# A hybrid decoder step: pipelined heads of the linear attention, key-row transposes inside two weight units, fourteen more pieces in the search stage

## The chip, the cores and the metric

One core of one Trainium2 chip runs the whole kernel. Its engines are TensorE (PE in the profile, with its weight loads as PEld), VectorE (DVE), ScalarE (ACT), GpSimd (POOL) and SyncE (SP), which here only issues DMAs. The metric is the device time of one execution in microseconds.

## What is computed

One inference step of a one-layer decoder: 1024 prompt rows behind 16 learned meta rows, and 64 rows of eight samples, 1104 rows in all, 1024 wide. All share one input projection `h @ w_in`, which is then split in twelve parts. From these follow two branches that a gate merges:

```python
# A) sparse attention: a lightning indexer picks the 256 best keys of each query
s = einsum('bqhd,bld->bqhl', qi, ki) * IDX_DIM ** -0.5
sc = einsum('bqhl,bqh->bql', relu(s), wi * IDX_HEADS ** -0.5)       # causal
_, idx = top_k(sc, topk);  att = gathered_attention(q, k[idx], v[idx], idx <= pos)
# B) gated linear attention, four heads of 128 keys and 256 values, chunks of 64
b = cumsum(loga, axis=2);  q_d = q * exp(b);  k_d = k * exp(-b)
attn = where(causal, q_d @ k_d.T, 0);  o_intra = attn @ v
u = (k * exp(b_last - b)).T @ v
s_next = exp(b_last) * s + u;  o = o_intra + q_d @ s
# merge and feed-forward
gla = rmsnorm(o) * silu(og)
merged = gates0 * (att @ w_proj_attn) + gates1 * (gla @ w_proj_gla)
h = LN(alpha * h + merged @ w_out);  h = LN(alpha * h + relu(h @ w_up) ** 2 @ w_down)
```

with `loga = log_sigmoid(a1 @ w_gla_a2 + b) / 16`. The samples also attend to 2048 cached rows each, through a page table, and have a recurrent state of their own. Results are the outputs, the new keys, values and index keys, and the states of the linear attention.

## The kernel before

**Weights and pieces.** The weights come as 73 units of 128 x 2048 float32 (1 MB). SP loads one (`load_unit`) into one of two buffers `raw`; GpSimd splits it in a high and a low half (`split`, lines 441 to 446: one tiny operation that waits for its turn, a cast, four subtractions of 512 columns; it counts `w_split`). Each product then takes three matmuls, high by high, high by low and low by high. Units 0 to 3 give index keys and index queries, 4 to 11 queries, keys and values of the other parts, 12 to 20 the parts wanted with rows on partitions (natural), 21 to 28 the gates, 29 to 32 the attention's projection (`U_PA`), 33 to 36 the one of the linear attention, and so on. From unit 4 to 28 the work of PE is cut in 177 pieces (`fill(f)`) of 24 matmuls, wide ones with 368 columns (f below 48 and from 129) and natural ones with 256. ACT copies each result out of its bank and issues its store (`fill_out`, line 1575).

**Stages** are parted by `barrier(eng, n)`, which all four engines and SP pass together. Where the pieces are done is a table of constants: nine under the index scores (`F_IDX`), up to 111 in the search stage (`F_EARLY`), six behind barrier 2 ahead of the attention (`F_START`), one per head (16) in the first attention block, 14 in the blocks between, 16 in the last, 14 in the attention of the samples.

```python
F_IDX = 9
F_EARLY = F_V + 7 * NT
F_START = F_EARLY + 6
```

**Index stage.** Behind units 2 and 3 PE transposes the keys (`kT3`, in nine tiles of rows, three each, line 932) to rows; DVE copies each (lines 1984 to 1986) once SP's store of the copy two before has landed. Then PE makes the index scores (lines 981 and 982) from `kiS` and the high and low halves of the queries, which SP loads (`load_qi`), ACT rounds (`qhi`) and DVE subtracts (`qlo`, line 1989).

**Search stage.** DVE finds the cut between the 256th and the next score by bisection. Each step counts with one pass over the scores (line 2025). PE does pieces.

**Behind barrier 2** SP copies the keys twice into `pP` (`dup_keys`), ACT copies them to `kS`, DVE subtracts the low half (lines 2097 to 2100), and then the attention runs over 9 blocks of rows by 16 heads. ACT takes the exponentials (line 1656).

**Linear attention (stage 5).** For each head, PE does two pieces of the attention's projection (`project`, lines 1225 to 1227), the logits of the head's gates (three matmuls into banks 0 to 2), four more pieces, and then the recurrence over ten tiles: tile 0 the meta rows, 1 to 8 two chunks of 64 rows each, 9 the samples. In a tile, `intra(n + 1)` makes the scores and transposes the keys of the next tile (lines 1255 to 1260), then come the state updates (line 1302), the products within a chunk (1313) and those with the state (1317). In the meantime DVE and ACT make ready the head's decays: logits to `zz`, exp, log, a running sum, three more exponentials (1741 to 1749). They have only one set of buffers `gq`, `gk`, `kd` and `dec`; so a head begins when the one before has been finished by DVE (`ga_head`). The pieces are multiplied into `gst` by DVE (`pa_gated`, line 2270), where the sigmoids of the gates stand: rows 2h and 2h + 1 (of eight) for the pieces of head h. ACT takes the sigmoids (`sigmoid`, line 1730) behind a head for the next. SP stores a head's two rows after tile 0 and loads the next two after tile 3.

```python
for h in range(GH):
    project(h, 0)
    project(h, 1)
    ...
    for q in range(2, 6):
        project(h, q)
    pe.wait_ge(ga_ready, h + 1)
```

SP loads the units of the next projection, `load_unit(U_PG + h, ...)`, after tile 0 of head h.

## Time and profile before

| | us |
|---|---|
| median of 3 runs (2740.43 to 2749.62) | 2747.19 |
| the profiled execution | 2743.32 |
| its span | 2741.6 |
| normalization and units 0 to 3 | 141.7 |
| to the first index score | 22.7 |
| index scores and search, to barrier 2 | 503.1 |
| to the first attention score | 25.0 |
| attention | 694.7 |
| linear attention | 259.5 |
| merge, output projection, feed-forward | 1094.9 |

The parts of the span were read from the timeline of the slowest core; the profiled execution's own time exceeds its span by 1.7 us. PE is busy for 2480.1 us (90% of the span), DVE 1345.9, GpSimd 747.9, ACT 690.5. Times in the rows are microseconds from the start of the span. A busy matmul overlaps with the next, so what one costs is read from the distance of two starts.

### The profile page before, as it was taken

How to read it: one execution, taken by the hardware profiler on the slowest of the kernel's cores; microseconds unless marked ns; L12 is line 12 of the kernel's file. 1: busy time of each engine (PE TensorE's matmuls, PEld its weight loads, DVE VectorE, ACT ScalarE, POOL GpSimd, SP SyncE). 2: the span in 40 equal slices, each digit the busy share in tenths (PEclk: the TensorE clock that was granted, in tenths of full speed). 3: DMA queues.
4: the chain of work that ended last, by engine and by line, in shares of the span. 5: the costliest groups of instructions: out<-in, count | busy, mean ns of one | idle time of the engine just before them, and what ended most of it. 6: DMA issues, size and time to landing. Idle time of an engine off the chain costs nothing.

```text
span 2741.6 us, 43071 instructions
## 1 busy us (share of the span) xinstructions
PE 2480.1 (90%) x16835; PEld 2187.5 (80%) x16835; DVE 1345.9 (49%) x2739; ACT 690.5 (25%) x1197; POOL 747.9 (27%) x578
## 2 busy tenths in 40 slices
PE   5968999995989998989889884999999999999996
PEld 5958889995878887867666664999989898898984
DVE  5147999997377775234444445324221322213227
ACT  3134121111335554122233333102201111011111
POOL 4311222321210100334411110326533334334343
PEclk9979999998999999999979995999999999999998
DMA  4242321322321110166644435240101111011101
GB/s 174 100 113 55 96 95 62 112 82 65 113 75 50 54 41 20 63 218 210 219 157 135 135 115 185 97 161 32 47 31 46 46 46 44 33 46 46 46 31 65
DMA packets 147848, 244.08 MB, mean 89 GB/s; under 512 B 42561, under 2 KB 115426, under 8 KB 138338
## 3 DMA queue, kind: packets, MB, share of 16 engines
q1 hardware_dynamic: 114082, 178.86, 20.0%
q0 software_dynamic: 9216, 33.56, 3.5%
q10 hardware_dynamic: 24384, 29.40, 3.0%
q8 instruction: 110, 1.80, 0.3%
q14 instruction: 56, 0.46, 0.1%
HBM read 180.01 MB, written 59.08 MB: 87 GB/s over the span
## 4 chain that ended last, share of the span: by engine, by line
PE 64%; DVE 21%; issue 5%; ACT 2%; DMA 2%; DVEq 2%; SPq 1%; POOL 1%; POOLq 0%; ACTq 0%; PEldq 0%
DVE masks L2025 7%; PE ps L1426 5%; PE ps L1427 5%; PE ps L1425 5%; PE ps L1406 4%; PE ps L1405 4%; PE ps L1407 4%; DVE maskS L2025 3%; PE ps L965 3%; PE ps L1092 3%; PE ps L966 3%; PE ps L967 3%; PE ps L1074 2%; PE ps L856 2%; PE ps L857 2%
## 5 line engine op out<-in xcount | busy, mean ns | idle before, releaser
L441 POOL TENSOR_TENSOR pool_go<-pool_go 128x1 f32<-128x1 f32 x71 | 17.3, 243 | 1622.0 <-PE ps L967 638.1
L2461 DVE TENSOR_TENSOR res<-res,ps 128x512 f32<-128x512 f32 (+1 forms) x270 | 184.8, 687 | 516.6 <-PE ps L1427 516.6
L446 POOL TENSOR_TENSOR w_lo<-raw,w_hi 128x512 fp32r<-128x512 f32 x284 | 374.0, 1348 | 20.5 <-issue 11.0
L965 PE MATMUL ps<-xt_hi,w_hi 128*128 128x368 f32 x768 | 259.9, 338 | 4.5 <-ACT kT L1575 4.4
L966 PE MATMUL ps<-xt_lo,w_hi 128*128 128x368 f32 x768 | 255.2, 332 | 0.0
L967 PE MATMUL ps<-xt_hi,w_lo 128*128 128x368 f32 x768 | 254.2, 331 | 0.0
L1406 PE MATMUL ps<-m_lo,w_hi 128*128 128x368 f32 x720 | 237.9, 330 | 0.0
L1407 PE MATMUL ps<-m_hi,w_lo 128*128 128x368 f32 x720 | 237.4, 330 | 0.0
L1405 PE MATMUL ps<-m_hi,w_hi 128*128 128x368 f32 x720 | 237.3, 330 | 0.0
L1425 PE MATMUL ps<-w_hi,a_hi 128*128 128x512 f32 (+1 forms) x576 | 227.1, 394 | 8.5 <-DVE res L2461 8.5
L1427 PE MATMUL ps<-w_lo,a_hi 128*128 128x512 f32 (+1 forms) x576 | 227.2, 394 | 0.0
L1426 PE MATMUL ps<-w_hi,a_lo 128*128 128x512 f32 (+1 forms) x576 | 226.9, 394 | 0.0
L957 PE MATMUL ps<-w_hi,xt_hi 128*128 128x256 f32 (+1 forms) x648 | 184.3, 284 | 30.7 <-DVEq L400 27.8
L2025 DVE TENSOR_SCALAR_CACHE_REDUCE masks<-isc,take 128x272 bf16<-128x272 f32 (+6 forms) x231 | 191.3, 893 | 3.2
L1575 ACT ACTIVATE kT<-ps 128x368 f32<-128x368 f32 (+1 forms) x168 | 73.4, 437 | 465.5 <-PE ps L967 269.6
L1817 ACT ACTIVATE rl<-ps 128x1104 f32<-128x1104 f32 x32 | 35.1, 1096 | 614.3 <-PE ps L1407 606.7
L958 PE MATMUL ps<-w_hi,xt_lo 128*128 128x256 f32 (+1 forms) x648 | 183.4, 283 | 0.0
L959 PE MATMUL ps<-w_lo,xt_hi 128*128 128x256 f32 (+1 forms) x648 | 183.3, 283 | 0.0
L965 PEld LDWEIGHTS ps<-xt_hi,w_hi 128*128 128x128 f32 x768 | 145.7, 190 | 19.3 <-issue 15.6
L957 PEld LDWEIGHTS ps<-w_hi,xt_hi 128*128 128x128 f32 (+1 forms) x648 | 120.6, 186 | 32.9 <-DVEq L400 28.1
L966 PEld LDWEIGHTS ps<-xt_lo,w_hi 128*128 128x128 f32 x768 | 145.4, 189 | 0.4 <-issue 0.2
L967 PEld LDWEIGHTS ps<-xt_hi,w_lo 128*128 128x128 f32 x768 | 145.4, 189 | 0.0
(345 smaller groups left out, 5880.0 us busy)
## 6 DMA issues: line engine op xcount, KB each, us to landing
raw<-w_stream SPq DMA_DIRECT2D x73, 1024.0 KB, 4.9
qT_d<-kT ACTq DMA_DIRECT2D x48, 184.0 KB, 1.9
gate_d<-kT ACTq DMA_DIRECT2D x48, 184.0 KB, 1.9
gst<-gate_d SPq DMA_DIRECT2D x16, 552.0 KB, 4.7
gvog_d<-kT ACTq DMA_DIRECT2D x64, 128.0 KB, 1.9
qraw<-qT_d SPq DMA_DIRECT2D x64, 128.0 KB, 3.0
part_d<-gst SPq DMA_DIRECT2D x8, 552.0 KB, 3.4
pst<-part_d SPq DMA_DIRECT2D x8, 552.0 KB, 5.9
```

Of the source, the lines that this page charges most:

```text
L446: last = pool.tensor_tensor(w_lo[:, s, part], raw[:, s, part], w_hi[:, s, part].bitcast(F32), ALU.subtract)
L957: pe.matmul(out, xt_hi[:, k, cols], w_hi[:, s, w], start=k == 0, stop=False)
L965: pe.matmul(out, hi, xt_hi[:, k, cols], start=k == 0, stop=False)
L966: pe.matmul(out, hi, xt_lo[:, k, cols], start=False, stop=False)
L967: last = pe.matmul(out, lo, xt_hi[:, k, cols], start=False, stop=k == KC - 1)
L1405: pe.matmul(out, hi, m_hi[:, k, cols], start=k == 0, stop=False)
L1406: pe.matmul(out, hi, m_lo[:, k, cols], start=False, stop=False)
L1407: last = pe.matmul(out, lo, m_hi[:, k, cols], start=False, stop=k == KC - 1)
L1425: pe.matmul(out, a_hi[:, a, k, cols], w_hi[:, s, w], start=k == 0, stop=False)
L1426: pe.matmul(out, a_lo[:, a, k, cols], w_hi[:, s, w], start=False, stop=False)
L1427: last = pe.matmul(out, a_hi[:, a, k, cols], w_lo[:, s, w], start=False, stop=k == 1)
L2025: dve.tensor_scalar(m, x, take[:r, j:j + 1].bitcast(F32), None, compare, ALU.add, accum_out=cnt[:r, j:j + 1])
```

## The change

Three things are changed at once.

First, in the linear attention the buffers of a head are doubled (`gq1`, `gk1`, `kd1`, `dec` with two rows, `zd` beside `zz`), and the heads run as a pipeline. Six pieces of projection stand ahead of head 0, as before. The other 18 are cut in steps of three matmuls and dealt out over the tiles (`PA_SHARE`: 5, 5, 4 and 4 in heads 0 to 3), between the products within a chunk and those with the state. The logits of head h + 1 are made in tiles 0 to 2 of head h, in the two banks of the pieces, and its decays are prepared by ACT and DVE between the tiles. The scores of a tile have one bank instead of two. Gates are loaded row by row, each once the row two before has been stored; the sigmoids of rows 2 and 3 stand ahead of the head loop, the others inside tiles. The last unit load of the stage goes out at its end.

Second, `keys_natural` sets the key transposes inside units 2 and 3, each behind a piece. Three pieces (`F_PRE`) stand ahead of the index scores. DVE's subtraction for `kiS` comes behind its copies of the transposed keys, and SP's loads of the index queries for blocks 1 and 2 behind the stores of these.

Third, `F_EARLY` goes from 111 to 125, and the work on `kS` moves to before barrier 2: SP's copies, ACT's high halves between pieces 93 and 102, and the low halves, which GpSimd makes between the splits of units 17, 18 and 19. `F_START` goes from 117 to 127: two pieces are left ahead of the attention, and four between its first and last block.

```diff
+F_PRE = 3
+F_IDX = F_PRE + 9
+F_EARLY = F_V + 8 * NT + 5
...
+PA_SHARE = (6, 5, 5, 4, 4)
...
+def pa_steps(h, n):
+    total = KC * PA_SHARE[h + 1]
+    return total * (n + 1) // 10 if h == GH - 1 else total * max(n - 1, 0) // 8
+def pa_tile(p):
+    if p < PA_SHARE[0]:
+        return -1
+    h = next(h for h in range(GH) if p < pa_first(h + 1))
+    return 10 * h + next(n for n in range(10) if pa_steps(h, n) >= KC * (p + 1 - pa_first(h)))
```

```diff
+            def keys_lo(n):
+                pool.wait_ge(ks_hi, n + 2)
+                pool.tensor_tensor(kS[HD:P, n, 0:TP], pP[HD:P, n % 2, 0:TP], kS[HD:P, n, 0:TP].bitcast(F32),
+                                   ALU.subtract).then_inc(ks_ok, 1)
+            split_units(2, 18)
+            split(0, 16 * 9 + 16, 17)
+            pool.wait_ge(w_split, 19)
+            keys_lo(0)
+            keys_lo(1)
+            pool.wait_ge(ks_ok, 3)
+            split(1, 16 * 9 + 16, 18)
+            pool.wait_ge(w_split, 20)
+            keys_lo(2)
+            keys_lo(3)
+            pool.wait_ge(ks_ok, 5)
+            split_units(20, U_PA - 1)
...
-            load_unit(5, 1, 4)
-            sp.wait_ge(st_out[0], 32)
-            sp.wait_ge(st_out[1], 32)
-            load_qi(1)
-            load_qi(2)
             for t in range(NT):
+                if t == 2:
+                    load_unit(5, 1, 4)
...
+            sp.wait_ge(st_out[0], 32)
+            sp.wait_ge(st_out[1], 32)
+            load_qi(1)
+            load_qi(2)
...
+            load_units(15, 19)
+            sp.wait_ge(c_ks_free, 1)
             for n in range(NKV):
                 if n >= 2:
-                    sp.wait_ge(c_ks_ok, n - 1)
+                    sp.wait_ge(ks_ok, n)
                 dup_keys(pP[:, n % 2, :], kT3[HD * (n % 2):HD * (n % 2) + HD, n // 2, :], c_ks_in[n % 2])
+                if n == 1:
+                    load_units(19, 20)
+            load_units(20, u)
```

```diff
+                    for g in range(GH - 1):
+                        if max(pa_tile(6 * g + 5) + 3, 2) == e:
+                            load_unit(U_PG + g, (U_PG + g) % 2, U_PG + g - 1)
...
+            def keys_natural(t):
+                if not 0 <= t < NT:
+                    return
                 r = rows_of(t)
+                if t == 0:
+                    pe.wait_ge(evac, 3)
                 if t >= 2:
                     pe.wait_ge(kn_ok, t - 1)
                 for c in range(3):
                     last = pe.transpose(ps[:r, 6 + t % 2, P * c:P * c + P], kT3[:, c, P * t:P * t + r], ident[:, :])
                 last.then_inc(kn_tr, 1)
...
-            pe.wait_ge(evac, 8)
+            for u in range(2, 4):
+                unit_f(u % 2, u + 1, [2 * u + c - 1 if 2 * u + c >= 2 else None for c in range(2)],
+                       (lambda j: keys_natural(6 * (u - 2) + j - 1)) if u >= 2 else None)
...
-            step = 0
+            pe.wait_ge(kn_ok, NT)
+            fill(0)
+            pe.wait_ge(evac, 8)
+            for f in range(1, F_PRE):
+                fill(f)
+            pe.wait_ge(ks_ok, 1)
+            step = F_PRE * KC
```

```diff
+            for step in range(2 * KC, KC * PA_SHARE[0]):
+                project(step)
+            pe.wait_ge(ga_ready, 1)
+            intra(0, 0)
+            for h in range(GH):
+                gq, done = gqs[h % 2], 0
                 for n in range(10):
-                    i, at0, r = order[n]
+                    i, at0, r = GT[n]
                     e = 10 * h + n
                     if n == 0:
...
                     pe.wait_ge(ga_am, e + 1)
                     pe.wait_ge(ga_kn, e + 1)
+                    if n == 1 and h + 1 < GH:
+                        pe.wait_ge(ga_z, 2 * h + 2)
+                        logits(h + 1, ((2, 1),))
+                    if n == 2 and h + 1 < GH:
+                        pe.wait_ge(ga_z, 2 * h + 3)
+                    todo = range(KC * pa_first(h) + done, KC * pa_first(h) + pa_steps(h, n))
+                    done = pa_steps(h, n)
...
+                            for step in todo[len(todo) * half // 4:len(todo) * (half + 1) // 4]:
+                                project(step)
+                        if h + 1 < GH:
+                            pe.wait_ge(ga_ready, h + 2)
+                            intra(h + 1, 0)
...
+                        for step in todo:
+                            project(step)
                     else:
                         for c in range(2):
                             rows = slice(CH * c, CH * c + CH)
                             pe.matmul(ps[rows, 6, 0:DV], at[rows, e % 2, :], gv[rows, i, :], start=True, stop=False)
+                        for step in todo:
+                            project(step)
...
+            sigmoid(gst, 2, 16, 0)
+            sigmoid(gst, 3, 16, 0)
             for h in range(GH):
-                act.wait_ge(ga_lg, h + 1)
...
+                        for m in range(2, KC - 2):
+                            if pa_tile(3 * m + 2) + 4 == 10 * h + n:
+                                sigmoid(gst, m + 2, 16, 0)
+                    if h + 1 < GH:
+                        if n == 1:
+                            z_out(h + 1, 2 * h + 2, ((0, 1, 1), (1, 2, 7)))
+                        if n == 2:
+                            z_out(h + 1, 2 * h + 3, ((2, 3, 1),))
+                        if n == 3:
+                            log_a(h + 1)
+                        if n == 4:
+                            log_b(h + 1)
+                        if n == 6:
+                            decay(h + 1)
+                        if n == 7:
+                            growth(h + 1)
+                        if n == 8:
+                            rest(h + 1)
```

In the code that takes the place of the heads' loop on DVE, `log_in`, `log_sums`, `queries`, `keys` and `keys_end` of head h + 1 come after tiles 3, 5, 7, 8 and 9 of head h.

**PE behind unit 3.** `ident,kT3` are the key transposes, `kiS,qhi` the index scores. Before:

```order
L932 MATMUL ps<-ident,kT 128x128 [waits kn_ok]
L932 MATMUL ps<-ident,kT 128x128 x2
L932 MATMUL ps<-ident,kT 80x128 [waits kn_ok]
L932 MATMUL ps<-ident,kT 80x128 x2
L981 MATMUL ps<-kiS,qhi 128x272 [waits evac,q_lo_ok,kn_ok,ks_ok]
L982 MATMUL ps<-kiS,qlo 128x272
```

and in the changed kernel, inside unit 3 (lines 933 to 935 are its pieces), and ahead of the scores (1046 to 1048 is `fill`):

```order
L935 MATMUL ps<-xt_hi,w_lo 128x368
L933 MATMUL ps<-xt_hi,w_hi 128x368
L934 MATMUL ps<-xt_lo,w_hi 128x368
L935 MATMUL ps<-xt_hi,w_lo 128x368
L1014 MATMUL ps<-ident,kT 80x128 [waits kn_ok]
L1014 MATMUL ps<-ident,kT 80x128 x2
L933 MATMUL ps<-xt_hi,w_hi 128x368
L934 MATMUL ps<-xt_lo,w_hi 128x368
```

```order
L1046 MATMUL ps<-xt_hi,w_hi 128x368
L1047 MATMUL ps<-xt_lo,w_hi 128x368
L1048 MATMUL ps<-xt_hi,w_lo 128x368
L1069 MATMUL ps<-kiS,qhi 128x272 [waits q_lo_ok,ks_ok]
L1070 MATMUL ps<-kiS,qlo 128x272
L1069 MATMUL ps<-kiS,qhi 128x272
```

The transposes moved from between the last piece of the unit and the first score to between pieces, and in front of the score three pieces of `fill` stand.

**ACT ahead of the first key copy.** `ken` is the key copy of a tile, `zz` and `bb` are the decays, `gst` the rows of the gates. Before:

```order
L1745 ACTIVATE zz<-bb 128x1104 [waits ga_step]
L1747 ACTIVATE zz<-bb 128x1104 [waits ga_step]
L1749 ACTIVATE zz<-zz 128x1104 [waits ga_step]
L1760 ACTIVATE ken<-ps 16x128 [waits ga_at]
L1760 ACTIVATE ken<-ps 128x128 [waits ga_at]
L1767 ACTIVATE zz,ssq<-ps 16x256 [waits ga_o]
L1768 ACTIVATE ostg<-ps 16x256
```

and in the changed kernel:

```order
L1866 ACTIVATE zz<-bb 128x1104 [waits ga_step]
L1870 ACTIVATE zz<-zz 128x1104 [waits ga_step]
L1842 ACT_TABLE_LOAD
L1842 ACTIVATE gst<-gst 128x1104 [waits g_in0]
L1842 ACTIVATE gst<-gst 128x1104 [waits g_in1]
L1893 ACTIVATE ken<-ps 16x128 [waits ga_at]
L1893 ACTIVATE ken<-ps 128x128 [waits ga_at]
L1900 ACTIVATE zd,ssq<-ps 16x256 [waits ga_o]
L1901 ACTIVATE ostg<-ps 16x256
L1848 ACTIVATE zz<-ps,ba 128x368 [waits ga_lg]
```

A table load and two sigmoids of `gst`, which wait for `g_in0` and `g_in1` (rows 2 and 3 loaded), came in between the last exponential and the first key copy; behind tile 0's copy stands a part of the next head's logits.

**PE in a tile of the recurrence.** `gq,kd` are the scores, `gv,ken` the state updates, `gv,at` the products within a chunk, `sx,gq` those with the state. Before, a whole tile:

```order
L1259 MATMUL ps<-gq,kd 64x64 [waits ga_kn,ga_am]
L1259 MATMUL ps<-gq,kd 64x64
L1260 MATMUL ps<-ident,gk 128x128
L1302 MATMUL ps<-gv,ken 128x256 [waits ga_s,ga_kn,ga_am]
L1302 MATMUL ps<-gv,ken 128x256
L1313 MATMUL ps<-gv,at 64x256 [waits ga_oe]
L1313 MATMUL ps<-gv,at 64x256
L1317 MATMUL ps<-sx,gq 64x256 [waits ga_s]
L1317 MATMUL ps<-sx,gq 64x256
```

and in the changed kernel, from the end of one tile into the next:

```order
L1314 MATMUL ps<-xt_hi,w_hi 128x368
L1315 MATMUL ps<-xt_lo,w_hi 128x368
L1316 MATMUL ps<-xt_hi,w_lo 128x368
L1427 MATMUL ps<-sx,gq 64x256 [waits ga_s]
L1427 MATMUL ps<-sx,gq 64x256
L1340 MATMUL ps<-gq,kd 64x64 [waits ga_kn,ga_am]
L1340 MATMUL ps<-gq,kd 64x64
L1341 MATMUL ps<-ident,gk 128x128
L1408 MATMUL ps<-gv,ken 128x256 [waits ga_s,ga_kn,ga_am]
L1408 MATMUL ps<-gv,ken 128x256
L1421 MATMUL ps<-gv,at 64x256 [waits ga_oe]
```

Steps of three matmuls (lines 1314 to 1316) came in ahead of the products with the state; five of them in this tile, of which the last is shown.

## Rows read from the trace of the kernel before

**Rows 1.** Busy times by stretch: us; PE, PEld, DVE, ACT, POOL busy; granted clock; DMA.

```profile
141.70:164.40 22.70, 6.65 (x30) 4.27 (x28) 8.75 (x20) 3.21 (x3) 7.95 (x6) 0.58 0.53 130
550.00:600.00 50.00, 50.00 (x426) 50.00 (x425) 45.15 (x71) 6.52 (x17) 14.12 (x12) 1.00 0.25 84
640.00:667.50 27.50, 0.00 (x0) 0.00 (x0) 25.95 (x27) 0.10 (x1) 6.71 (x5) 0.57 0.01 3
667.50:692.50 25.00, 20.23 (x144) 19.00 (x144) 6.58 (x13) 8.01 (x13) 0.00 (x0) 0.93 0.60 139
1387.20:1646.70 259.50, 232.96 (x1320) 165.12 (x1320) 114.99 (x224) 93.57 (x208) 28.53 (x24) 0.91 0.41 134
1453.20:1517.40 64.20, 57.78 (x331) 40.38 (x330) 28.54 (x56) 23.41 (x53) 7.32 (x6) 0.92 0.43 140
```

**Rows 2.** Timeline, end of the search, DVE: start, duration, instruction, idle before.

```profile
640.30 1.50 DVE L2047 SCALAR_TENSOR_TENSOR cut<-low_m,cut 64x1 int32<-64x1 int32 x1
...
642.12 2.35 DVE L2025 TENSOR_SCALAR_CACHE_REDUCE maskS<-iscS,take 64x2056 bf16<-64x2056 f32 x1
...
646.96 2.35 DVE L2025 TENSOR_SCALAR_CACHE_REDUCE maskS<-iscS,take 64x2056 bf16<-64x2056 f32 x1
...
650.08 2.35 DVE L2025 TENSOR_SCALAR_CACHE_REDUCE maskS<-iscS,take 64x2056 bf16<-64x2056 f32 x1
```

**Rows 3.** Timeline, first index scores, PE.

```profile
164.36 0.57 PE L981 MATMUL ps<-kiS,qhi 128*128 128x272 f32 x1 [3.19 <-DVE qlo L1989]
...
207.53 0.70 PE L981 MATMUL ps<-kiS,qhi 128*128 128x392 f32 x1 [4.99 <-DVE qlo L1989]
```

**Rows 4.** Timeline, index stage, the queue of SP.

```profile
199.97 1.27 SPq L610 DMA_DIRECT2D qraw<-qiT_d  x2
```

**Rows 5.** Chain of waits, first attention block: start, duration, what.

```profile
706.12 0.59 PE ps L1092 x8
...
713.84 0.59 PE ps L1092 x8
...
746.01 0.59 PE ps L1092 x8
...
756.23 0.59 PE ps L1092 x8
```

**Rows 6.** Timeline, a later attention block, ACT.

```profile
871.52 0.85 ACT L1656 ACTIVATE pP<-pP,mx 128x656 f32<-128x656 f32 x1
...
879.61 0.84 ACT L1656 ACTIVATE pP<-pP,mx 128x656 f32<-128x656 f32 x1 [1.10 <-DVE mx L2125]
...
884.32 0.84 ACT L1656 ACTIVATE pP<-pP,mx 128x656 f32<-128x656 f32 x1 [0.17 <-DVE mx L2125]
```

**Rows 7.** Timeline, start of the linear attention, ACT.

```profile
1416.49 1.13 ACT L1749 ACTIVATE zz<-zz 128x1104 f32<-128x1104 f32 x1 [2.93 <-DVEq L2309]
1419.60 0.27 ACT L1760 ACTIVATE ken<-ps 16x128 f32<-16x128 f32 x1 [1.99 <-PE ps L1260]
```

**Rows 8.** Timeline, tiles of the first head, PE.

```profile
1435.33 1.23 PE L1302 MATMUL ps<-gv,ken 64*128 64x256 f32 x4
...
1439.20 0.70 PE L1302 MATMUL ps<-gv,ken 64*128 64x256 f32 x4
...
1441.44 0.70 PE L1302 MATMUL ps<-gv,ken 64*128 64x256 f32 x4
```

**Rows 9.** Timeline, start of the linear attention, GpSimd.

```profile
1418.51 0.50 POOL L441 TENSOR_TENSOR pool_go<-pool_go 128x1 f32<-128x1 f32 x1 [48.25 <-PE ps L1227]
...
1420.99 4.93 POOL L446 TENSOR_TENSOR w_lo<-raw,w_hi 128x512 fp32r<-128x512 f32 x4 [0.15 <-issue]
```

**Rows 10.** The page, DMA issues: count, KB each, us to landing.

```profile
raw<-w_stream SPq DMA_DIRECT2D x73, 1024.0 KB, 4.9
...
gst<-gate_d SPq DMA_DIRECT2D x16, 552.0 KB, 4.7
...
part_d<-gst SPq DMA_DIRECT2D x8, 552.0 KB, 3.4
```

380 lines of the change are left out of this document (223 added, 157 removed).

## The prediction, made from the kernel before alone

> **What bounds the kernel now.** I read four views in this order. First the busy times by stretch [rows 1]: in the search stage (550 to 600 us) PE is busy all 50 us, at the full granted clock, with 426 matmuls of 256 columns, while DVE is busy for 45 of them; but from 640.0 to 667.5 PE has no matmul at all and DVE is busy for 25.95 of 27.5. So the search stage ends on DVE, PE having run out of pieces 27.5 us early. The next 25 us (to the first attention matmul at 692.5) hold 144 matmuls, six pieces of projection that stand before the attention. The linear attention stage (1387.2 to 1646.7, 259.5 us) has 233 us of busy PE at a mean clock of 0.91, and one head of it, 64.2 us, has 57.8. Then the order of time on each engine: DVE's counting passes at the end of the search [rows 2], PE and SP around the first index scores [rows 3, 4], the chain of waits in the first attention block [rows 5], ScalarE's exponentials in a later block [rows 6], and the linear attention on ACT, PE and GpSimd [rows 7 to 9]. Last the landing times of DMAs [rows 10]. Everywhere but at the end of the search PE is the engine that the end waits for; a piece moved elsewhere helps where it fills idle PE and costs its PE time where it lands.
>
> A piece is 24 matmuls. At 50 us for 426 one of 256 columns takes 0.117 us, so a natural piece takes 2.82 us; by columns (368/256) a wide one takes 4.05.
>
> **Transposes inside units 2 and 3.** Unit 3 ends at 141.7 and the first score starts at 164.36 [rows 3]. Of the 22.7 us between them PE is busy for 6.65, at a mean clock of 0.58 [rows 1]: the 27 transposes there wait in turn for DVE's copies and their stores. In the new order they stand behind pieces of the units: 27 of them, each 0.12 us (half a natural matmul's columns would give 0.06, so this is the dear end; 3.2 us), with the waits covered by the piece before (4.05 us each against two stores). Behind them stand three pieces, 12.1 us of PE, under which the chain of the first queries (copy, store, load, two halves of the split) runs. So the first score comes at about 141.7 + 3.2 + 12.1 = 157.0, 7.4 earlier. The work of three pieces is thereby also done, and in the first two blocks PE, no longer coming from a pause, should be at full clock (3 us, an estimate: some 10 us of such work now run at half of it). Against that check stands SP: its load for the fifth score block goes out at 199.97 [rows 4] and PE waits for it until 207.53 [rows 3]; SP's queue is pulled forward by the key stores that no longer stand ahead of it. I take 10.3 us for all of it, the 7.4 and the 3 about; the floor is 0 (if the chain of the first queries takes over) and the ceiling 14.
>
> **Fourteen more pieces in the search stage.** PE ended at 640.0, now 10.3 earlier and 12.1 less, the three pieces having been done: 617.6. Add 14 natural pieces, 39.5: 657.1, and about 3 for the last store. DVE ended at 667.5; it comes 10.3 earlier, and has 0.5 of new memsets. GpSimd now makes the low halves of the four key blocks in that stretch, 1040 columns each. A pass of 512 columns takes it 1.23 us (4.93 for four, [rows 9]), so 2.5 each, 10 in all. What that costs DVE I read from a weight split that fell into the counting passes: a pass from 646.96 to 650.08 takes 3.12, the one from 642.12 takes 4.84, and a 0.15 us operation at 640.30 took 1.50 [rows 2]. So 6.7 us of GpSimd [rows 1] cost 1.7 + 1.35 = 3.1, 0.46 for each; ten cost 4.6. DVE ends at 667.5 - 10.3 + 0.5 + 4.6 = 662.3, still later than PE with its stores (660): **-5.2**, bounds -10 (no contention) and 0. The cover is thin: should PE be 3 us later, it would set the end.
>
> The Trainium skill's page "SBUF — State Buffer" (section "Who interferes with whom") says that a VectorE instruction with two SBUF inputs and a GpSimd instruction that reads SBUF exclude each other for a whole instruction, the later one blocking fully. It speaks against moving key subtractions to GpSimd here; the 1.50 instead of 0.15 agrees in kind [rows 2].
>
> **Start of the attention.** Of the 25.0 us between barrier and first score [rows 1], PE is busy for 20.2 with six pieces and pauses 4.8 for keys and queries. Now two pieces stand there, and keys are ready before: 2 × 20.2/6 = 6.7, and part of the 4.8 for the first queries, 8.5 in all: **-16.5** (11.5 or 6 would give -13.5 or -19).
>
> **First attention block.** It has one piece per head as before, but pieces 117 to 126 are gone, all natural; ten wide ones take their place. A pair of heads takes 713.84 - 706.12 = 7.72 with natural pieces and 756.23 - 746.01 = 10.22 with wide ones [rows 5]: 1.25 for each of ten, **+12.5** (10 to 16).
>
> **The later blocks** had 14 pieces between them and have 4. Two exponentials with a piece take 879.61 - 871.52 = 8.09, two without 884.32 - 879.61 = 4.71 [rows 6]: a piece costs 3.4 here; elsewhere PE alone would say 4.05, and where DVE's maxima are late less. I take 3.0 each: **-30** (-25 to -40).
>
> **Linear attention.** Its first 32 us (six pieces, log and exponentials of head 0) are unchanged, up to the first key copy of ACT at 1419.60 [rows 7]. Then a new wait: ACT has the sigmoids of gate rows 2 and 3 in front of that copy. Row 3 can be loaded only after the gated row 1 has been stored: the last piece is gated at about the time of that copy (DVE does it 1 to 2 us behind PE's last piece), then 3.4 to store and 4.7 to load [rows 10] and a sigmoid as wide as the 1.13 us pass [rows 7]: 9.2 and the issues of two DMAs, **+10**. In the order, PE's tile and DVE stand behind it, and nothing else is there to do: PE has all its first six pieces behind it.
> Work of PE: a head window has 57.8 busy at a clock of 0.92. The level is either 2.4 or 1.2 GHz (a state matrix product takes 0.70 or 1.23, [rows 8]), so 16% of it is at the lower: 57.8 - 4.6 = 53.2 at full clock, of which six pieces and the logits are 26.3 and the recurrence 26.9. After the first 32 us there come three such heads and a recurrence: 186.5. In the old order the heads stand at 259.5 - 32 = 227.5. In the new one the pieces (5, 5, 4, 4) lie in steps of three matmuls in the recurrence tiles, and a tile's own 2.24 us (1439.20 to 1441.44, [rows 8]) grows to 4 to 5, which covers the exchange with ACT and DVE. Waits that stay, my estimates: evacuating the logits out of the banks that the pieces need, 2.5 in three heads; the sample tile's products on DVE, 1.2 in four; change of head, 1.4 in three; and two tiles in which ACT has a sigmoid and a preparation pass, with their table loads, ahead of the key copy, 2.4 each: 21.3. Bounds: none of them (0), or as much as now, 6.4 a head, 25.7. Full clock, since PE no longer pauses between tiles. 32.0 + 10 + 186.5 + 21.3 = 249.8: **-9.7**, bounds -31 and +7 (16% at the lower clock again, 16 us).
>
> **End of that stage.** The last weight load of the stage goes out only after all stores, behind GpSimd's split, 7.4 us from 1418.51 to the end of its last pass [rows 9] when it starts at the last piece, and itself takes 4.9 to land [rows 10]; the loads of the next stage queue behind it, and before it stood 35 us earlier (259.5 - 32 - 3 × 64.2, the last recurrence). **+5** (+2 to +9).
>
> **Sum** against the profiled execution, 2743.3: -5.2 - 16.5 + 12.5 - 30 - 9.7 + 5 = -43.9, so 2699.4. That execution is 3.9 below the median of the runs shown, so on their scale 2703; I write 2700.
>
> **Rivals.**
> A: the waits in the linear attention are hidden. For it: a tile filled with steps has 2 us more than before in which ACT and DVE can answer. Against: the wait for row 3 of the gates stays. -21 in that stage: 2679, and with a later block at its better bound 2670.
> B: the linear attention gets no faster. For it: ACT now stands in one queue for key copies, squares, gates and preparation of the next head; if each row of gates costs what row 3 does, and the clock stays at 0.92 on average, the stage is 16 us more than I say: 2716.
> C: the search's end. GpSimd's passes hold DVE for their whole 10 us, not 4.6: DVE at 667.7 and the sum at 2705. By the page named above this is what would happen if each of the four met such a VectorE instruction. That the transposes' chain is not covered belongs here too: 10 us later, 2710.
> D, slower than before: the clock. The head windows have 16% at 1.2 GHz today, at places where PE stood 1 to 3 us before; should the many short new waits (a wait per step and tile) keep it low, each us of the 186.5 of work done there costs one more. The gain of 44 is used up, and 8 lost, when 52 of 186.5, 28%, run so; with 60% the time is 2700 + 112 = 2812. Against: more columns per tile than before, not fewer.
> That the change doesn't do what it says can be left out of the chances: the order of PE shows pieces and transposes where the words have them.
>
> **How the numbers follow.** Forecast 0.58, A 0.2, B 0.12, C 0.08, D 0.02. The first four are all faster by more than 0.3% (8 us, which is about what a measurement of this kernel can tell from none). Faster 0.96, the same 0.02 (B with C), slower 0.02. The range runs from A's 2670 to B's 2716; what is beyond it is D, A with every bound at its end and B with C.
>
> **What would show it.** First score at about 157, not 164; barrier after the search at 662 with DVE busy up to it and PE pausing 4 to 5 us, not 27; first attention score 8 to 9 us behind it; pairs of heads of 10.2 us throughout the first block; about 250 us instead of 259.5 for the linear attention, with a pause of PE of 10 us ahead of the first key copy; a mean clock near 1 in the heads. The prediction is wrong if the head windows show pauses of PE longer than 2 us per tile, or if the first attention blocks are bound by DVE or the exponentials, so that fewer pieces gain nothing.

## The result, and the profile after

| | before | changed |
|---|---|---|
| median, us | 2743.05 (20 runs, 2737.31 to 2750.81) | 2735.36 (20 runs, 2722.81 to 2739.42) |
| span of the profiled execution | 2741.6 | 2731.4 |

The changed kernel takes 0.9962 of the time before, 95% interval 0.9951 to 0.9974: 0.4% less, where 2700 was forecast. The page begins so:

```profile
span 2731.4 us, 43100 instructions
...
PE 2496.1 (91%) x16835; PEld 2187.3 (80%) x16835; DVE 1351.8 (49%) x2735; ACT 695.1 (25%) x1206; POOL 762.6 (28%) x582
...
PEclk9999999999999999999899875999999999999998
```

PE has the same 16835 matmuls and is busy 16 us longer ([rows 1] have the stretches before). Where that lies, the busy times by stretch show (us; PE, PEld, DVE, ACT, POOL busy; granted clock; DMA share; GB/s). The first is from DVE's first counting pass to its last work ahead of barrier 2, the second from there to the first attention score, then the linear attention up to its first state update, its heads together, and head 0 to head 3 apart:

```profile
256.00:670.30 414.30, 406.94 (x2856) 381.19 (x2856) 388.66 (x782) 71.26 (x155) 115.50 (x89) 0.99 0.29 92
670.40:678.60 8.20, 7.68 (x49) 7.47 (x50) 1.24 (x4) 1.33 (x3) 0.00 (x0) 0.78 0.65 208
1354.70:1395.60 40.90, 31.82 (x163) 28.78 (x163) 15.75 (x26) 18.04 (x17) 7.24 (x6) 0.88 0.59 195
1395.60:1634.20 238.60, 219.55 (x1158) 140.57 (x1158) 103.20 (x199) 79.83 (x200) 16.20 (x12) 0.85 0.33 106
1395.60:1451.60 56.00, 52.37 (x297) 34.22 (x297) 27.43 (x53) 19.73 (x50) 0.00 (x0) 0.92 0.31 99
1451.60:1515.70 64.10, 57.84 (x306) 37.81 (x306) 29.45 (x54) 26.01 (x56) 8.08 (x6) 0.87 0.41 132
1515.70:1583.40 67.70, 59.54 (x282) 36.44 (x282) 30.10 (x53) 24.88 (x55) 8.11 (x6) 0.76 0.33 108
1583.40:1634.20 50.80, 49.80 (x273) 32.09 (x273) 16.22 (x39) 9.21 (x40) 0.00 (x0) 0.88 0.24 79
```

Placed beside the same stretches before, step by step:

| step | before | changed | difference | forecast |
|---|---|---|---|---|
| end of DVE's index sums | 259.9 | 250.05 | -9.9 | -10.3 |
| from there to DVE's first counting pass | 1.2 | 5.9 | +4.7 | 0 |
| counting and selection, to barrier 2 | 406.3 | 414.3 | +8.0 | +5.1 |
| barrier 2 to the first attention score | 25.1 | 8.3 | -16.8 | -16.5 |
| first attention block | 59.8 | 72.2 | +12.4 | +12.5 |
| blocks 1 to 7 | 337.4 | 306.1 | -31.3 | -30 |
| block 8 and the samples | 297.4 | 297.8 | +0.4 | 0 |
| linear attention to the first state update | 33.2 | 40.9 | +7.7 | +10 |
| its four heads | 226.3 | 238.6 | +12.3 | -19.7 |
| end of PE there to the next stage's first transpose | 16.6 | 19.7 | +3.1 | +5 |
| rest | 1078.3 | 1077.5 | -0.8 | 0 |

The eleven differences sum up, but for rounding, to the 10.2 us between the spans. Nine of them are within 3 us of the forecast; the pieces in and ahead of the attention did what they should. Pairs of heads in the first block are 10.2 apart throughout, as the chain of waits has it (start, duration, what; [rows 5] before):

```profile
693.22 0.59 PE ps L1180 x8
...
703.44 0.59 PE ps L1180 x8
```

**The end of the search.** DVE's index sums end 9.9 us earlier, but the first counting pass starts only 5.2 earlier. On DVE (start, duration, instruction) a few short operations lie between:

```profile
248.64 1.33 DVE L2157 SCALAR_TENSOR_TENSOR isc<-relu,winat,isc 128x1040 f32<-128x1040 f32 x1 [0.67 <-ACT relu L1705]
250.05 1.80 DVE L2160 TENSOR_TENSOR isc<-isc,tri 128x128 f32<-128x128 f32 x1
251.78 3.81 DVE L2163 TENSOR_SCALAR wb<-d,wsel 128x16 f32<-128x16 f32 x4
...
255.96 0.50 DVE L2174 TENSOR_SCALAR_CACHE_REDUCE masks<-isc,take 128x272 bf16<-128x272 f32 x1
```

and GpSimd splits a weight unit at that very time:

```profile
248.81 2.90 POOL L470 CAST w_hi<-raw 128x2048 fp32r<-128x2048 f32 x1
251.85 4.93 POOL L474 TENSOR_TENSOR w_lo<-raw,w_hi 128x512 fp32r<-128x512 f32 x4
```

The addition of the mask `tri` at 250.05 took 0.29 before and takes 1.80; the four products at 251.78 took 0.64 and take 3.81. Then, in the search itself, GpSimd is busy for 115.5 us (99.9 before) and DVE for 388.7 (380.9 before): 15.6 us more of GpSimd, 7.8 more of DVE, half of it. Both stretches hold the same 14 weight splits; 9.7 us of GpSimd's 15.6 are the key passes, and most of the rest is that its own subtractions are held longer beside DVE (the four of the split at 521.5 take 8.51 us in the changed kernel). DVE's 230 counting passes over the prompt's scores take 205.7 us in both. What grew are the selections that follow the counting: by 5.2 us for the prompt's blocks, around 500 and 522 to 533 us, where two splits now fall and one fell before (the longest scan there takes 3.99 instead of 2.33), and by 1.7 us for the samples' rows, at the end.

**The heads of the linear attention.** PE pauses less in them than before, and is busy for 219.6 us in 238.6. But the granted clock is 0.85 there, against 0.91 before, and 0.76 in head 2. From the records of matmuls and of the clock one gets three numbers for a stretch: the time without a matmul (pauses), the busy time at 1.2 GHz, and the work, as it would be all at 2.4 GHz (busy time less half of that at 1.2).

| heads, us | length | pauses | busy at 1.2 GHz | work |
|---|---|---|---|---|
| before | 226.3 | 23.1 | 40.5 | 182.9 |
| changed | 238.6 | 19.1 | 63.7 | 187.7 |

Work (186.5 forecast) and pauses (21.3) are near what was worked out. The lower clock costs half of 63.7, 31.9 us, and 0 were forecast. Where it falls, head 2 shows; the same view of busy times, in pieces of 4 us at its beginning, and then from its tile 9 into head 3:

```profile
1520.00:1524.00 4.00, 3.42 (x10) 1.29 (x10) 0.62 (x2) 0.59 (x2) 0.00 (x0) 0.57 0.45 150
1524.00:1528.00 4.00, 2.02 (x11) 0.95 (x9) 0.67 (x3) 2.53 (x5) 0.00 (x0) 0.50 0.12 39
1528.00:1532.00 4.00, 2.66 (x9) 1.29 (x10) 1.37 (x3) 1.25 (x3) 0.00 (x0) 0.50 0.09 27
1532.00:1536.00 4.00, 4.00 (x23) 3.43 (x22) 0.81 (x1) 0.35 (x2) 0.00 (x0) 0.73 0.02 4
1564.90:1595.60 30.70, 30.13 (x91) 17.45 (x93) 6.12 (x17) 3.20 (x10) 0.00 (x0) 0.50 0.26 82
```

The last row is nearly half of the 63.7 us, and it is not a stretch of pauses. PE stood still for 2.58 us, until 1565.16, and then worked almost without a break: 30.13 of the row's 30.70 us are busy, with the products of tile 9, the first tiles of head 3 and steps of the projection between them, all at 1.2 GHz. So the clock fell during a pause, but work without pauses did not bring it back at once.

PE's timeline at the first of these places (start, duration, instruction, idle before and what ended it) shows tiles 0 to 2. Tiles 0 and 1 have no step of the projection; PE waits for the logits' bank, and then 3.3 us for the key copy of tile 2, ahead of the first step:

```profile
1516.31 1.50 PE L1322 MATMUL ps<-a1T,wa 16*128 16x368 f32 x4
...
1520.58 1.56 PE L1322 MATMUL ps<-a1T,wa 16*128 16x368 f32 x2 [1.29 <-ACT zz L1848]
...
1525.54 0.48 PE L1341 MATMUL ps<-ident,gk 128*128 128x128 f32 x1
1529.34 1.22 PE L1408 MATMUL ps<-gv,ken 64*128 64x256 f32 x4 [3.32 <-ACT ken L1893]
...
1531.54 0.67 PE L1314 MATMUL ps<-xt_hi,w_hi 128*128 128x368 f32 x1
```

and ACT's at the second wait: a square and copy, a table load, the sigmoid of a gate row, a part of the logits, and only then the key copy `ken`:

```profile
1525.82 0.38 ACT L1901 ACTIVATE ostg<-ps 128x256 f32<-128x256 f32 x1
1526.21 1.28 ACT L1842 ACT_TABLE_LOAD   x1
1527.50 1.12 ACT L1842 ACTIVATE gst<-gst 128x1104 f32<-128x1104 f32 x1
1528.53 0.55 ACT L1848 ACTIVATE zz<-ps,ba 128x368 f32<-128x368 f32 x1
1528.98 0.27 ACT L1893 ACTIVATE ken<-ps 128x128 f32<-128x128 f32 x1
```

So PE's pause behind the sigmoid is the time that ACT takes from 1526.21 to 1529.25.

### The profile page after: what moved, and what is told of

It reads as the page before. It is cut to its first block, busy times and chain, and to the rows that moved or that the text cites. A ratio compares the mean times of both kernels' runs of the same rounds, so it can differ in the third digit from the quotient of the medians.

```text
span 2731.4 us, 43100 instructions
## 1 busy us (share of the span) xinstructions
PE 2496.1 (91%) x16835; PEld 2187.3 (80%) x16835; DVE 1351.8 (49%) x2735; ACT 695.1 (25%) x1206; POOL 762.6 (28%) x582
## 4 chain that ended last, share of the span: by engine, by line
PE 63%; DVE 22%; issue 6%; ACT 3%; DVEq 2%; DMA 2%; POOL 1%; SPq 0%; POOLq 0%; ACTq 0%; PEldq 0%
DVE masks L2174 7%; PE ps L1537 5%; PE ps L1536 5%; PE ps L1535 5%; PE ps L1516 4%; PE ps L1515 4%; PE ps L1517 4%; PE ps L1046 3%; DVE maskS L2174 3%; PE ps L1047 3%; PE ps L1048 3%; PE ps L1180 2%; PE ps L1162 2%; PE ps L933 2%; PE ps L934 1%
## 5 line engine op out<-in xcount | busy, mean ns | idle before, releaser
L469 POOL TENSOR_TENSOR pool_go<-pool_go 128x1 f32<-128x1 f32 x71 | 15.6, 219 | 1593.2 <-PE ps L1048 584.4
L474 POOL TENSOR_TENSOR w_lo<-raw,w_hi 128x512 fp32r<-128x512 f32 x284 | 379.6, 1368 | 20.3 <-issue 10.8
L1535 PE MATMUL ps<-w_hi,a_hi 128*128 128x512 f32 (+1 forms) x576 | 227.0, 394 | 8.5 <-DVE res L2643 8.5
L1046 PEld LDWEIGHTS ps<-xt_hi,w_hi 128*128 128x128 f32 x768 | 145.8, 190 | 20.7 <-issue 16.1
L1766 ACT ACTIVATE pP<-pP,mx 128x144 f32<-128x144 f32 (+8 forms) x144 | 106.0, 736 | 142.8 <-DVE mx L2272 140.5
```

The lines of the kernel that those rows point to most:

```text
L474: last = pool.tensor_tensor(w_lo[:, s, part], raw[:, s, part], w_hi[:, s, part].bitcast(F32), ALU.subtract)
L1046: pe.matmul(out, hi, xt_hi[:, k, cols], start=k == 0, stop=False)
L1535: pe.matmul(out, a_hi[:, a, k, cols], w_hi[:, s, w], start=k == 0, stop=False)
```

## The experiments

Ratios are against the kernel before on the same chip, with 95% intervals. The stretches are those of the tables above.

**1. The parts apart.** The diff was applied in parts: all but the linear attention (`no_heads`), that alone (`heads_only`), the transposes with the three pieces alone (`transposes_only`), and the fourteen pieces with the key halves alone (`search_only`). The parts differ from the two kernels by whole hunks of the change, so no diff is repeated here.

> The changed kernel with the linear attention (its buffers, SP's loads and stores, PE, ACT and DVE of that stage) put back as it was; transposes and the fourteen pieces stay changed. Theory 1, the pipelined heads themselves cost time: from the start of that stage to the end the changed kernel takes 1376.7 us against 1354.4 before, so this one should be 22 us faster than the changed kernel, a span near 2709, ratio to before about 0.988. Theory 2, the pieces taken out of the attention are what makes the later stage slow (PE's clock, DMA): the linear attention stays at about 280 us and the ratio at 0.996.

> The kernel before with only the pipelined heads of the linear attention. Theory 1: slower than before by 22 us, ratio 1.008; PE in that stage some 70 us at 1.2 GHz where it was 45, and about as long idle as before. Theory 2: the linear attention takes about 260 us here and the ratio is within 0.998 to 1.002.

> The kernel before with only the key transposes inside units 2 and 3 and the three pieces ahead of the index scores. The last index sum on DVE should end 9.9 us earlier, as in the changed kernel. If the search is DVE's alone, the whole 9.9 arrives, ratio 0.9964. If GpSimd's weight splits that come to lie over DVE's short operations take it back, as they did in the changed kernel (its first counting pass came only 5.2 us earlier), about 5 us arrive, ratio 0.998.

> The kernel before with only the fourteen pieces and the key halves moved into the search stage. Here PE is 12.1 + 10 us later in that stage than in the changed kernel: it ended at 639.5, and 14 pieces of 2.82 us put it at 679. So PE should set barrier 2, at 680 to 683 instead of 667.5 (+14), whatever GpSimd costs DVE; then -17 at the start of the attention, +11 in its first block and -31 in the later ones: -23, ratio 0.9916. If DVE still sets it, at 679 or later, the split and key passes of GpSimd have cost it 12 us or more.

| | median us | ratio | interval |
|---|---|---|---|
| no_heads | 2713.7 | 0.9883 | 0.9864 to 0.9902 |
| heads_only | 2769.2 | 1.0088 | 1.0073 to 1.0104 |
| transposes_only | 2740.9 | 0.9986 | 0.9977 to 0.9995 |
| search_only | 2725.6 | 0.9929 | 0.9913 to 0.9945 |

The pipelined heads cost 0.9% alone, and 0.8% on top of the rest; what else the change has gives 1.2%. In `no_heads` the heads take 224.9 us:

```profile
1391.30:1616.20 224.90, 199.68 (x1163) 137.23 (x1162) 99.44 (x198) 79.25 (x195) 26.35 (x23) 0.92 0.40 135
```

Worked out as above, that is 25.2 us of pauses, 32.3 at 1.2 GHz and 183.5 of work. Against this kernel, which has all else in common with it, the changed one pauses 6.1 less in the heads, works 4.2 more and loses 15.7 more to the clock: 13.7 us longer. In `heads_only` they take 230.9 with 46.0 at 1.2 GHz, and the kernel still is 24.9 us above the median before: 4.6 of that in the heads, 7.0 ahead of them, 3.1 behind, 3.8 before the stage in this execution, and most of the rest in the difference between this execution (2761.2, the fastest of five) and the median. So the same order of work had 46 us at the lower clock in one surrounding and 64 in the other. The sequential heads vary too: in the six traces that have them, the time at 1.2 GHz is 26.8 to 40.5 us.

`search_only` shows the cover that the prediction called thin. PE comes out of it last: behind its last piece it waits for the barrier only 2.5 us (PE's timeline, first matmul behind the barrier)

```profile
683.36 0.39 PE L979 MATMUL ps<-w_hi,xt_hi 128*128 128x256 f32 x1 [2.51 <-ACTq L401]
```

so PE ended at 680.8 against 679 worked out, DVE had been done at 676.6, and the barrier was at 683.3. With the transposes' pieces on top it is DVE again, at 672.6. That is why the two parts together give more (1.17%) than alone (0.14% and 0.71%). The transposes alone arrive at a seventh of a per cent: the first counting pass came 2.8 us earlier and barrier 2 1.3. The 5 us of the expectation was too much, and so were the 9.9 us for the index sums: here their end is 7.5 us earlier (252.46 against 259.93). Of the eleven traces with this order of the index stage, the first counting pass starts at 258.4 to 258.6 us in four and at 255.6 to 256.8 in seven; so one execution tells this gain only to some 3 us.

**2. The clock in the heads.** To the changed kernel matmuls were added whose result nobody reads (`busy_matmuls`; the lines that make them wait for a free bank are left out here):

```diff
+                    if n in (0, 1, 2, 9):
+                        ...
+                        for k in range(9):
+                            pe.matmul(ps[:, 4, 0:N3], xt_hi[:, 0, 0:P], xt_hi[:, k % KC, 0:N3], start=True, stop=True)
                     pe.wait_ge(ga_am, e + 1)
                     pe.wait_ge(ga_kn, e + 1)
```

> The changed kernel plus nine matmuls of 368 columns, whose result nobody reads, in tiles 0, 1, 2 and 9 of each head, ahead of the waits for ACT's key copies: 144 matmuls, 24 us of PE at full clock, a part of it in pauses. In the changed kernel the heads (1395.6 to 1634.2, 238.6 us) are 187.7 us of PE's work at full clock, 31.9 us that 63.7 us of it at 1.2 GHz cost, and 19.2 us of pauses. Clock theory: PE goes to 1.2 GHz where a head's tiles 0 to 2 and 9 give it little to do; with the added work the time at 1.2 GHz falls below 25 us, and the heads take less than 238 us in spite of 24 us more work, the kernel 0 to 15 us less than the changed one. Waits theory: what counts is the work and the waits; the heads take 10 to 20 us longer, ratio to before 1.000 to 1.005.

The heads took 227.0 us, 11.6 less, with 26.8 us more work; PE's time at 1.2 GHz fell from 63.7 to 10.2 us, its pauses from 19.1 to 7.4. The kernel: 2726.2, ratio 0.9942 (0.9924 to 0.9960), 0.2% under the changed kernel's 0.9962, with intervals that overlap. The busy times of the heads:

```profile
1398.40:1625.40 227.00, 219.62 (x1293) 151.50 (x1293) 103.23 (x199) 79.99 (x201) 16.19 (x12) 0.98 0.34 112
```

The added work costs 26.8 us; 11.7 of it are won back because it stands in pauses, and 26.7 because less is done at the lower clock. All 19.1 us of pauses could not have held the added work: without a change of the clock the heads would be at least 7.7 us longer, not 11.6 shorter. That shows the clock at work, and speaks against the waits alone.

**3. The sigmoids later** (`gates_later`). In the changed kernel:

```diff
-            sigmoid(gst, 2, 16, 0)
-            sigmoid(gst, 3, 16, 0)
+            gate_row_at = {3: 2, 5: 3, 15: 4, 19: 5, 25: 6, 32: 7}
...
-                        for m in range(2, KC - 2):
-                            if pa_tile(3 * m + 2) + 4 == 10 * h + n:
-                                sigmoid(gst, m + 2, 16, 0)
+                        if 10 * h + n in gate_row_at:
+                            sigmoid(gst, gate_row_at[10 * h + n], 16, 0)
```

> The changed kernel with the sigmoids of gate rows 2 to 7 in tiles 3, 5, 15, 19, 25 and 32 (counted through all heads) where ACT has nothing to prepare, instead of rows 2 and 3 ahead of the first key copy and 4 to 7 in tiles 10, 17, 22 and 29. If the pauses of PE that show behind those sigmoids (5.6 us ahead of the first state update, 3.3 us in tile 22) are all there is, 9 us less than the changed kernel, ratio to before 0.993. If the clock falls because of such pauses, more than that: the time at 1.2 GHz in the heads falls from 64 us by 20 or more, 19 us or more less in all, ratio 0.989.

2712.6 us, ratio 0.9894 (0.9873 to 0.9914), 0.7% under the changed kernel. The way to the first state update is 34.4 us instead of 40.9, and the heads 222.5 instead of 238.6:

```profile
1356.40:1390.80 34.40, 30.92 (x162) 28.23 (x163) 15.76 (x26) 14.64 (x14) 3.05 (x3) 0.94 0.64 213
1390.80:1613.30 222.50, 206.98 (x1159) 133.76 (x1157) 103.28 (x199) 81.97 (x202) 20.39 (x16) 0.91 0.36 117
```

Pauses in the heads fell by 3.5 us and the time at 1.2 GHz by 27.6 (63.7 to 36.1). Of 16.1 us in the heads, then, 13.8 are clock and 3.5 pauses (work is 1.2 more). The expectation had 19 as the least for the clock theory; heads and the way to them gave 22.6 in the traces. Both together (`gates_busy`):

> Both of the former: sigmoids later and the added matmuls. Clock theory: time at 1.2 GHz under 20 us in the heads, and the pipelined heads no slower than the sequential ones (226 us), the kernel near 2714, ratio 0.989. Waits theory: the added 24 us of work show, ratio 0.998 to 1.002.

```profile
1393.50:1613.10 219.60, 215.42 (x1294) 147.89 (x1293) 103.28 (x199) 82.10 (x202) 17.45 (x14) 1.00 0.36 116
```

The time at 1.2 GHz is 0.8 us, the pauses 4.2, the work 215.0, and the heads take 219.6. The ratio is 0.9904 (0.9879 to 0.9928), level with `gates_later`: the added work costs what filled pauses and the clock give back, no more. Without it, and with the clock kept, this order would need some 204 us (an estimate: the 222.5 of `gates_later` less half of its 36.1 us at 1.2 GHz).

**4. Real work in place of the added** (`own_bank`). The next head's logits got a bank of their own, the transposes one instead of two, and the steps an even share of each tile; the sigmoids moved as well, to tiles that are in part others than in `gates_later`:

```diff
-    return total * (n + 1) // 10 if h == GH - 1 else total * max(n - 1, 0) // 8
+    return total * (n + 1) // 10
...
-                pe.transpose(ps[:r, 2 + e % 2, 0:DK], gk[:, at0:at0 + r], ident[:, :]).then_inc(ga_at, 1)
+                pe.transpose(ps[:r, 2, 0:DK], gk[:, at0:at0 + r], ident[:, :]).then_inc(ga_at, 1)
...
+                    if n < 3 and h + 1 < GH:
+                        pe.wait_ge(ga_z, 3 * h + 1 + n)
+                        logits(h + 1, ((n, 3),))
```

> The changed kernel with a bank of PSUM of their own for the next head's logits: the key transposes of the recurrence use one bank instead of two, and the other takes the three parts of the logits, one in each of tiles 0 to 2. So the projection pieces need not wait for them, and their steps are spread evenly over all ten tiles of a head, tiles 0 and 1 too. Gate rows 2 to 7 get their sigmoids in tiles 1, 5, 9, 15, 25 and 29. Clock theory: real work stands where the added matmuls stood, so PE stays at 2.4 GHz: the heads take 189 us of work, under 10 us for the clock and 10 to 15 us of pauses, 205 to 215 us against 222.5 with later gates alone and 224.8 of sequential heads; the kernel near 2697, ratio 0.983. If the clock doesn't depend on where the pieces stand: as with later gates alone, ratio 0.989. If the single transpose bank makes PE wait for ACT in each tile, 0.3 us by 36 more: ratio 0.993.

This fell. The ratio is 0.9937 (0.9919 to 0.9954) and the heads take 229.0 us, more than with later sigmoids alone:

```profile
1392.20:1621.20 229.00, 210.32 (x1161) 136.59 (x1159) 101.11 (x199) 82.25 (x202) 22.08 (x17) 0.92 0.34 114
```

18.7 us are pauses, 37.5 us are at 1.2 GHz, the work is 191.6. Of the 6.5 us more than with later sigmoids alone, 3.2 are pauses, 2.7 work and 0.7 clock. Tile 9 of a head still has a pause of up to 2.5 us. So an even spread of the real work, together with these other changes, did not keep the clock up as the added work did; what layout would, is open. The last load of the stage was then moved, first in this kernel (`own_bank_load`), then in that of experiment 3 (`gates_load`):

> The same, with the last weight load of that stage (unit 36) moved from ahead of barrier 5 to behind the first four loads of the next stage. From the end of PE's work in the linear attention to the first transpose of the next stage it is 19.7 us in the changed kernel, 16.6 before. If the load, waiting for GpSimd's split, is what keeps the next stage's loads back: 3 us less than the run before it, ratio 0.982. If the stores do, no difference.

> The changed kernel with the later gate sigmoids of the run before (gates_later, ratio 0.9894) and the last weight load of the linear attention's stage moved behind the next stage's first four loads. That load took 2.3 us off the way from PE's last work to the next stage's first transpose in the run own_bank_load (17.4 instead of 19.7). If it does so here too, ratio 0.9886, level with the kernel without pipelined heads (0.9883); if that was chance, 0.9894.

Moving the weight load took the way from PE's end to the next stage's first transpose from 19.7 us to 17.4 in both kernels (`gates_load`: 1613.7 to 1631.1). Ratios: 0.9938 (0.9915 to 0.9960) for `own_bank_load`, the same as without it, and 0.9898 (0.9877 to 0.9920) for `gates_load`, which doesn't tell 2 us from nothing. The 2.3 us are there in the traces; in the times they can't be seen.

**5. GpSimd and the end of the search.** From `no_heads`, GpSimd's key passes cut to 8 columns (`short_key_lows`):

```diff
-                pool.tensor_tensor(kS[HD:P, n, 0:TP], pP[HD:P, n % 2, 0:TP], kS[HD:P, n, 0:TP].bitcast(F32),
+                pool.tensor_tensor(kS[HD:P, n, 0:8], pP[HD:P, n % 2, 0:8], kS[HD:P, n, 0:8].bitcast(F32),
```

> The kernel with transposes and fourteen pieces but without pipelined heads, where GpSimd's four subtractions for the low halves of the keys are cut from 1040 columns to 8 (the low halves stay unsubtracted for the rest, so that part of the computation is left out). It prices GpSimd's 9.7 us of key passes on DVE, which sets the end of the search. From the two traces, 21.5 us more of GpSimd in the search stretch cost DVE 12.1 us, 0.56 for each: 5.4 us less than with the whole passes, ratio to before 0.9864. If an overlapping instruction is held for its whole length: up to 9.7 us less, 0.985. If only the splits cost and the key passes do not: no difference, 0.988.

Ratio 0.9887 (0.9864 to 0.9909), as without the cut. In the trace the last counting pass but one started 3.2 us earlier (646.0 instead of 649.2), 0.33 for each of the 9.7 us of GpSimd. The last started 4.5 us earlier (649.1 instead of 653.6), but 1.3 of these come from a weight split, which lengthens a short operation between the two passes in `no_heads` (1.41 instead of 0.15) and comes just too late for it here. But at barrier 2 it was 1.1 (671.5 and 672.6). DVE's last steps now lay under a whole weight split:

```profile
651.80 2.71 DVE L2100 TENSOR_SCALAR eqb<-iscS,take 64x2056 bf16<-64x2056 f32 x1
654.58 5.37 DVE L2102 TENSOR_TENSOR_SCAN iscS<-eqb 64x2056 f32<-64x2056 bf16 x1
660.01 3.17 DVE L2104 SCALAR_TENSOR_TENSOR eqb<-iscS,need,eqb 64x2056 bf16<-64x2056 f32 x1
663.26 2.16 DVE L2111 TENSOR_TENSOR eqb<-maskS,eqb 64x2056 bf16<-64x2056 bf16 x1
665.49 5.63 DVE L2113 TENSOR_SCALAR maskS<-eqb 64x2048 bf16<-64x2048 bf16 x1
```

and GpSimd in turn took 12.97 us for the four subtractions that take it 4.93 elsewhere [rows 9]:

```profile
653.57 12.97 POOL L450 TENSOR_TENSOR w_lo<-raw,w_hi 128x512 fp32r<-128x512 f32 x4
```

The Trainium skill's page "SBUF — State Buffer" (section "Who interferes with whom") says that a VectorE instruction with two SBUF inputs contends with a GpSimd instruction that reads SBUF, and that whichever takes the shared ports first blocks the other for a whole instruction. Here the trace agrees in kind, and in both directions: the operation with two inputs at 660.01 takes 3.17 us and the one at 663.26 takes 2.16, where 2.35 and 1.22 are their times without GpSimd (below), and GpSimd is held as well. But the comparison at 651.80 (2.71 instead of 1.28) and the scan at 654.58 (5.37 instead of 4.43), which read one tensor each, are lengthened too; and counting passes (2.35 us, with and without a split beside them) aren't touched.

> The kernel with transposes and more pieces in the search but without pipelined heads, with eight more pieces in the search stage instead of fourteen (119 instead of 125). The sixth unit's last piece then comes behind the barrier, and with it the weight split that lay over the end of DVE's search (651 to 659 us in the run with fourteen). If splits brought along by pieces are what took 7 us of the expected 10, the search ends 2.5 to 4 us earlier than in that run (672.6), at about 669. If it is only the key passes, no difference at the barrier. The six pieces go back to the attention: 6 by 3 us there, less 6 by 1.25 us in its first block, so the kernel as a whole 7 to 10 us slower than that run, ratio 0.991 to 0.992.

With eight pieces more instead of fourteen (`eight_pieces`), the split at 651 is gone. The same steps of DVE, free of it:

```profile
649.83 2.35 DVE L2064 TENSOR_SCALAR_CACHE_REDUCE maskS<-iscS,take 64x2056 bf16<-64x2056 f32 x1
...
652.49 1.28 DVE L2100 TENSOR_SCALAR eqb<-iscS,take 64x2056 bf16<-64x2056 f32 x1
653.85 4.43 DVE L2102 TENSOR_TENSOR_SCAN iscS<-eqb 64x2056 f32<-64x2056 bf16 x1
658.35 2.35 DVE L2104 SCALAR_TENSOR_TENSOR eqb<-iscS,need,eqb 64x2056 bf16<-64x2056 f32 x1
660.78 1.22 DVE L2111 TENSOR_TENSOR eqb<-maskS,eqb 64x2056 bf16<-64x2056 bf16 x1
```

1.28 and 4.43 instead of the 2.02 and 5.37 that `no_heads` has with a split beside them:

```profile
653.58 2.35 DVE L2064 TENSOR_SCALAR_CACHE_REDUCE maskS<-iscS,take 64x2056 bf16<-64x2056 f32 x1
...
656.24 2.02 DVE L2100 TENSOR_SCALAR eqb<-iscS,take 64x2056 bf16<-64x2056 f32 x1
658.34 5.37 DVE L2102 TENSOR_TENSOR_SCAN iscS<-eqb 64x2056 f32<-64x2056 bf16 x1
```

From the first counting pass to barrier 2 it takes 411.1 us instead of 414.2. The kernel is at 0.9921 (0.9903 to 0.9939), some 10 us above `no_heads` (0.9883): the six pieces cost more in the attention than 3 us of search, as expected.

## Why the prediction was wrong

**The step that failed.** It is the sentence "Full clock, since PE no longer pauses between tiles", in the sum for the linear attention. PE's work (187.7 against 186.5) and pauses (19.1 against 21.3) were right; the clock was not. Of the miss of 33.7 us in span (-10.2 measured, -43.9 forecast), 31.9 are this term. The lower clock had cost 20.3 us before (half of 40.5); the prediction saw it in [rows 1], priced it at 16 from one head, and gave all of it back. It costs 31.9 now. The reason given was wrong on its own terms too, since the same sum listed 21.3 us of pauses; and it does not hold in itself, as PE ran 30.7 us at 1.2 GHz with hardly a pause, from 1564.9 to 1595.6. Experiments 2 and 3 show that it is the clock. Moving the sigmoids gave back 13.8 of the 31.9; the other 18.1 are near what the clock cost before, and only the added matmuls removed them. Why the clock stays low with this mixture of work is not shown.

**The rivals.** D named this mechanism and its price ("each us of the 186.5 of work done there costs one more"): 31.9 of 187.7, 17%, went at 1.2 GHz, where 28% would have made the kernel slower than before. B took the old share, 16 us, and saw the waits as the main thing. A, the waits hidden, did not happen. The range ended at B's 2716 and should have reached to a point between B and D: a part of PE's work at the lower clock somewhat above today's.

**The search** missed by 7.6 us. The price for GpSimd's time (0.46, read from one split) was rather high for the key passes (measured: 3.2 us for 9.7, which is 0.33), and it was laid on them alone. What the sum left out is that the weight splits change their places. The shift of the whole search by 5 to 10 us and the pieces put into it move each split to other operations of DVE: one came to lie on the short operations ahead of the first counting pass (+4.7), two instead of one on the selection for the prompt's blocks (+5.2), one on the last selection (+1.7, 2.02 + 5.37 against 1.28 + 4.43). The operations between counting passes, on which they lie less now, grew by only 0.8 us in all, key passes included.

**Two smaller terms.** The wait for row 3 of the gates made the way to the first state update 7.7 us longer and not 10. The price was over-sized, the mechanism as described: the pause stands where it was forecast, 5.59 us ahead of the first state update, behind ACT's key copy:

```profile
1395.58 1.19 PE L1404 MATMUL ps<-gv,ken 16*128 16x256 f32 x2 [5.59 <-ACT ken L1893]
```

The end of the stage gave +3.1 and not +5. The wait at barrier 5 for the load was 2.3 of it, by the last two runs.

**What held**: the transposes (-9.9), the start of the attention (-16.8), the first block (+12.4) and the later ones (-31.3), each within 1.5 us of the forecast in the profiled executions. The first score came at 157.7, with 157.0 forecast. That the -9.9 falls so near the -10.3 is in part luck: `transposes_only` has -7.5 for the same term. The others rest on durations of the same work under the same load in the trace. What failed rests on a claim of how a mixture would behave that the trace did not have.

**A better version.** `no_heads`, at 0.9883, beats both kernels. `gates_later`, at 0.9894, is level with it, so that pipelining the heads gains nothing over running them one after the other, even with its sigmoids in better places.

## What to carry to other kernels

When small pieces of dense work are spread over a loop with waits, take the granted clock of the mixed stretch from the trace as a term of its own, with its old value as the first guess. It was worth 32 us here, more than all pauses of PE in the stretch. A stretch without pauses is no proof of the full clock. And when work is moved into a stage or a stage is shifted, list what other engines do beside it (here the weight splits), and look on which operations of the engine that sets the end they will fall.

## What was not expected of the hardware

144 matmuls whose result nobody reads, 26.8 us of work, made the heads 11.6 us shorter: they took PE's time at 1.2 GHz there from 63.7 us to 10.2 and stood in 11.7 us of pauses. PE ran for 30.7 us at 1.2 GHz while busy for 30.13 of them. Four GpSimd subtractions of 512 columns took 12.97 us instead of 4.93 beside VectorE's last selection (a comparison, a scan and two operations with two inputs). And two executions of the same order of work in the heads, with and without the moved pieces ahead, had 63.7 and 46.0 us at the lower clock; what makes that difference is not settled.
